# Expert products with the weights stationary and the rows moving, 128 columns wide

## What was changed

Gate and up exchange their operands: a 128x128 piece of the weights is the stationary operand and the tile's transposed rows, 128 wide, are the moving one. The results come with the hidden units on the partitions, four groups of 128 side by side in the same PSUM bank. Silu and the multiplication stay as they are, the transposes of their result and its PSUM bank fall away, and ScalarE and VectorE split the result out of SBUF. ScalarE waits for the down product of the tile before instead of for the transposes.

```diff
@@ scalar
-                        a.wait_ge(aT_ready, g + 1)
-                        a.activation(aT_hi[:, :, :], aT_p[:, :].rearrange("p (k c) -> p k c", k=KF), ACT.Copy)\
+                        a.wait_ge(prod_ready, g + 1)
+                        a.wait_ge(y_ready, g * 2 + 2)
+                        a.activation(aT_hi[:, :, :], prod[:, :].rearrange("p (k c) -> p k c", k=KF), ACT.Copy)\
                          .then_inc(a_hi, 1)
@@ vector
-                        v.tensor_tensor(aT_lo[:, :, :], aT_p[:, :].rearrange("p (k c) -> p k c", k=KF),
+                        v.tensor_tensor(aT_lo[:, :, :], prod[:, :].rearrange("p (k c) -> p k c", k=KF),
                                         aT_hi[:, :, :].bitcast(FP32), ALU.subtract).then_inc(a_ready, 1)
@@ tensor
-                            for k in range(KD):
-                                c = c0 + k // KC
-                                w = slice((k % KC) * F, (k % KC + 1) * F)
-                                if k % KC == 0:
-                                    pe.wait_ge(*split_count(e, c, False))
-                                mm = product(out_p[:, 0:F], xT_hi[:, k, :], xT_lo[:, k, :], w_hi[:, c, w],
-                                             w_lo[:, c, w], k == 0, k == KD - 1)
+                            for j in range(KF):
+                                for k in range(KD):
+                                    c = c0 + k // KC
+                                    w = slice((k % KC) * F + j * P, (k % KC) * F + (j + 1) * P)
+                                    if j == 0 and k % KC == 0:
+                                        pe.wait_ge(*split_count(e, c, False))
+                                    mm = product(out_p[:, j * P:(j + 1) * P], w_hi[:, c, w], w_lo[:, c, w],
+                                                 xT_hi[:, k, :], xT_lo[:, k, :], k == 0, k == KD - 1)
                             mm.then_inc(ready, 1)
                         transposes(g * 16 + 32)
                         down(g - 1)
-                        pe.wait_ge(prod_ready, g + 1)
-                        for j in range(KF):
-                            mm = pe.transpose(aT_p[:, j * P:(j + 1) * P], prod[:, j * P:(j + 1) * P], ident[:, :])
-                        mm.then_inc(aT_ready, 1)
```

More of the change, by code:

```diff
@@ L1497, in experts @@
         bank = [ctx.enter_context(nc.psum_tensor(f"e_bank{i}", [P, TOK], FP32)) for i in range(8)]
-        gate_p, up_p, aT_p, tp, yp = bank[0], bank[1], bank[2], bank[4:6], bank[6:8]
+        gate_p, up_p, tp, yp = bank[0], bank[1], bank[4:6], bank[6:8]
         raw_in, hi_ready, lo_ready = weights["raw_in"], weights["hi_ready"], sem("e_lo_ready")
@@ L1503, in experts @@
         act_ready, prod_ready = sem("e_act_ready"), sem("e_prod_ready")
-        aT_ready, a_hi, a_ready = sem("e_aT_ready"), sem("e_a_hi"), sem("e_a_ready")
+        a_hi, a_ready = sem("e_a_hi"), sem("e_a_ready")
         rows_in, x_at_set = sem("e_rows_in"), sem("e_x_at_set")
```

## The program it belongs to

```python
def _hier_moe(h, w_rg, b_rg, w_re, b_re, w_gate, w_up, w_down):
    ...
    order = jnp.argsort(eid)
    sizes = jnp.bincount(eid, length=N_EXPERTS).astype(jnp.int32)
    tok_s = tok[order]
    xs = xt[tok_s]
    a = jax.nn.silu(lax.ragged_dot(xs, w_gate, sizes)) * lax.ragged_dot(xs, w_up, sizes)
    ys = lax.ragged_dot(a, w_down, sizes) * weight.reshape(-1)[order][:, None].astype(h.dtype)
    out = jnp.zeros_like(xt).at[tok_s].add(ys)
    return out.reshape(B, L, D)
```

## The kernel as it stood

| | before |
|---|---|
| time, median of two runs | 4224.43 us |
| profiled execution | 4211.02 us, span 4209.0 us |
| granted TensorE clock | 0.99 |
| TensorE matmul busy, whole span | 4103.9 us (98%) |
| VectorE busy, whole span | 2045.3 us (49%) |
| ScalarE busy, whole span | 1423.7 us (34%) |
| GpSimd busy, whole span | 740.6 us (18%) |
| matmul records of gate and up | 3 x 1312 |
| matmul records of down | 3 x 664 |

### Its profile

One profiled execution on the slowest core, in us unless ns is written; L12 is line 12 of the kernel. 1 busy time (PEld: TensorE's weight loads), 2 busy tenths in 40 slices (PEclk: granted clock), 3 DMA queues, 4 the chain that ended last, 5 costly groups with the idle time before them and its releaser, 6 DMA issues. The chain is left out here.

```text
span 4209.0 us, 60644 instructions
## 1 busy us (share of the span) xinstructions
PE 4103.9 (98%) x20066; PEld 3411.4 (81%) x20067; DVE 2045.3 (49%) x3161; ACT 1423.7 (34%) x2510; POOL 740.6 (18%) x1020
## 2 busy tenths in 40 slices
PE   8999999999999999999999999599999999999997
PEld 7888888888888888888888888487888888888886
DVE  3554443443433433433433433577656566765664
ACT  2422311311311311311311311366555555655553
POOL 2000000001001000000000000234333333333333
PEclk9999999999999999999999999799999999999999
DMA  8786456455455455555555545577756466765562
GB/s 245 245 306 243 145 193 198 161 192 189 170 190 189 171 189 190 176 184 190 180 180 187 183 180 184 209 238 246 256 172 237 164 234 214 255 212 191 197 217 85
DMA packets 278468, 840.53 MB, mean 200 GB/s; under 512 B 47952, under 2 KB 99408, under 8 KB 226688
## 3 DMA queue, kind: packets, MB, share of 16 engines
q1 hardware_dynamic: 228400, 716.61, 50.0%
q0 software_dynamic: 49936, 121.90, 8.6%
HBM read 717.60 MB, written 178.45 MB: 213 GB/s over the span
## 5 line engine op out<-in xcount | busy, mean ns | idle before, releaser
L1095 PE MATMUL bank<-hT_hi,w_slot 128*128 128x512 f32 x2176 | 862.5, 396 | 8.7 <-DVE w_slot L883 7.2
L1097 PE MATMUL bank<-hT_hi,w_slot 128*128 128x512 f32 x2176 | 849.0, 390 | 0.0
L1096 PE MATMUL bank<-hT_lo,w_slot 128*128 128x512 f32 x2176 | 848.5, 390 | 0.0
L1727 PE MATMUL e_bank<-e_w_hi,e_xT_hi 128*128 128x512 f32 x1312 | 521.9, 398 | 14.2 <-DVE e_xT_lo L1653 12.2
L1729 PE MATMUL e_bank<-e_w_hi,e_xT_lo 128*128 128x512 f32 x1312 | 514.2, 392 | 0.0
L1728 PE MATMUL e_bank<-e_w_lo,e_xT_hi 128*128 128x512 f32 x1312 | 513.2, 391 | 0.0
L1658 DVE TENSOR_TENSOR e_w_lo<-e_raw,e_w_hi 128x1024 fp32r<-128x1024 f32 x384 | 443.9, 1218 | 115.4 <-ACT e_w_hi L1609 115.4
L1095 PEld LDWEIGHTS bank<-hT_hi,w_slot 128*128 128x128 f32 x2176 | 409.1, 188 | 106.6 <-issue 25.0
L1097 PEld LDWEIGHTS bank<-hT_hi,w_slot 128*128 128x128 f32 x2176 | 409.1, 188 | 87.3
L1096 PEld LDWEIGHTS bank<-hT_lo,w_slot 128*128 128x128 f32 x2176 | 409.6, 188 | 81.4
L1609 ACT ACTIVATE e_w_hi<-e_raw 128x1024 fp32r<-128x1024 f32 x376 | 366.2, 1053 | 0.0
(11 more groups left out here) (325 smaller groups left out, 6674.8 us busy)
## 6 DMA issues: line engine op xcount, KB each, us to landing
w_slot<-split_weights SPq DMA_DIRECT2D x353, 1024.0 KB, 4.8
e_raw<-in_w_exp_gate_dram SPq DMA_DIRECT2D x128, 512.0 KB
e_raw<-in_w_exp_up_dram SPq DMA_DIRECT2D x128, 512.0 KB
e_raw<-in_w_exp_down_dram SPq DMA_DIRECT2D x128, 512.0 KB
split_weights<-w_slot SPq DMA_DIRECT2D x50, 1024.0 KB, 5.7
h_rows<-h_rows SPq DMA_DIRECT2D x64, 512.0 KB, 7.6
x_rows<-in_x_dram SPq DMA_DIRECT2D x32, 512.0 KB, 5.4
raw<-in_w_in_dram SPq DMA_DIRECT2D x30, 512.0 KB, 6.9
```

Source lines behind the costliest of these rows:

```text
L1095: pe.matmul(out, hi, x_hi, start=first, stop=False)
L1096: pe.matmul(out, hi, x_lo, start=False, stop=False)
L1097: return pe.matmul(out, lo, x_hi, start=False, stop=last)
L1727: pe.matmul(out_p, hi, x_hi, start=first, stop=False)
```

## On the chip

The kernel now needs 19.2% more time.

| | before | after |
|---|---|---|
| time, median | 4224.43 us | 5028.07 us |
| ratio to before, 95% interval | | 1.1922 [1.1894, 1.1949] |
| span of the profiled execution | 4209.0 us | 5026.2 us |
| granted TensorE clock | 0.99 | 0.988 |
| TensorE matmul busy | 4103.9 us | 4936.0 us |

What follows compares the result with a forecast made beforehand. TensorE was taken to bound the expert tiles from 2700 us on. Gate and up from 10.9 to 21.1 us, less 0.43 us of transposes, gave +9.8 us a tile, +803 us for 82 tiles: 5,030 us, range 4,960 to 5,300.

Steps and rivals of the forecast that it cites:

- The size of the step: Gate and up products: 128 moving columns with a weight load each take 0.11 us, where 512 columns take 0.227 us.
- The sum: Experts stage: gate and up from 10.9 to 21.1 us, transposes 0.43 us less; +9.8 us a tile, +803 us for 82.
- That narrow products of this type might stream four times slower: Gate and up: 0.21 us a product, kernel about 6,700 us; one chance in four together with the falling clock.
- That the clock might fall: TensorE: granted clock falls as loads take half the array's time, about 6,700 us; one in four together with slow streaming.
- The other engines have slack: Experts stage: engines besides TensorE have slack; ScalarE's new wait ends about where its wait for the transposes ended.
- TensorE bounds the stage before: Experts stage before the change: TensorE bounds it, with 14.2 us idle before gate and up in 1,500 us.
- the strongest way to end not slower: Gate and up: loads overlap fully, products stay at 10.9 us a tile, saved transposes give 35 us: 4,190 us.
- The term for the transposes: Experts tiles: four transposes of the product go away, 0.43 us a tile, 35 us for 82 tiles.

## Review

### Why the prediction was right, and where a step of it failed

**The main cause: each product pays for loading 128 stationary columns.** Turning the operands made 192 products of 128 moving columns per tile out of 48 of 512, and each loads its own stationary 128x128 operand first. The timeline after shows one product every 0.111 us, before one every 0.227 us; so gate and up take 21.3 us a tile instead of 10.9, and the kernel 5028.07 us instead of 4224.43. Three runs show that the load sets the 0.111 us. With 64 stationary columns in place of 128 the step fell to 0.060 us and the kernel to 4227.86 us; with 256 moving columns it only rose to 0.120 us (5142.94 us); with 64 moving columns it stayed at 0.11 us wherever the clock was granted in full. At half the clock (1.2 GHz) it was 0.213 us, 256 cycles, two per stationary column. Load and columns one after the other, a cycle for each, would fit 0.111 us as well but would give 0.080, 0.160 and 0.080 us in those three runs. The Trainium skill, "TensorE: Matmul & The Clock Gate", section "LDWEIGHTS (loading the stationary operand)", gives a load the time of its columns divided by 1.2 GHz, 107 ns for 128; the trace agrees at the full clock (0.111 us) and shows twice that at half the clock. Its section "Back-to-back issue gap" says that load and matmul, pipelined, both set the spacing. The runs bear that out in so far as the load sets it at 64 and 128 moving columns and the columns at 512 (0.227 us); its figure for 128 columns is about 81 ns, and the 0.111 us measured here decides for this kernel.

**The size of the step: right.** The prediction had no row with this number type (F32R) at 128 columns. It took 0.11 us from eight float32 transposes and from plain float32 products of the routing, both 128 wide. Measured: 0.111 us.

**The sum: right.** Forecast were 21.1 - 10.9 - 0.43 = 9.8 us a tile and 803 us for 82 tiles, 5,030 us in all; measured were 5028.07 us, 804 us above the median of before, and 817 us between the two profiled spans. That it came within 2 us is partly luck: the kernel before itself took from 4201 to 4227 us in its runs, and terms that the sum did not have nearly cancel. The first tile at half the clock added about 20 us (192 x (0.213 - 0.111)); against it, the transposes gave back 44 us instead of 35, and the time in the stage without a matmul fell from 35 to 21 us. The other 17 us between the spans would be 0.001 us in each of the 15,744 products.

**That narrow products of this type might stream four times slower: no.** That was the prediction's costly case, 0.21 us for a product. The product took 0.111 us, and with twice the columns 0.120 us. The price of about 6,700 us that it set on this case is too high by its own terms: 192 x 0.21 us = 40.3 us a tile gives 4,224 + 82 x (40.3 - 10.9 - 0.43) = 6,600 us.

**That the clock might fall: hardly here, but the risk was real.** With 128 moving columns a full clock stayed full, and the mean was 0.988. But these products did not raise a low clock: it stood at 0.50 when the stage began and stayed there for the 41 us of the first tile's gate and up. With 512 columns in the kernel before it was back after about 4 us. With 64 moving columns and the same loads it fell to 0.50 for most of each tile, and the kernel took 6441.36 us.

**"The other engines have slack", and TensorE bounds the stage before: this step failed.** GpSimd had hardly any slack. In the 1,507 us of the experts stage of the kernel before it waited 398.3 us for the rows it gathers to land and 214.2 us for its scatters, but only 23.6 us for TensorE and 71 us for TensorE, VectorE and ScalarE together. Without these 71 us its chain of gathers and scatters is 17.5 us a tile, and TensorE's matmuls are busy for 17.9 us a tile (1,471.5 / 82): two paces that are nearly the same. With the four transposes alone taken from the kernel before, TensorE did 33 us less and the time stayed at 4213.25 us against 4213.89 (ratio 1.0002); with GpSimd's wait for its gathered rows to land taken out as well it was 4160.59 us (0.9874). What removing that wait gives by itself, with the transposes in place, was not measured. The prediction named 4,190 us as the strongest way to end not slower, the loads hidden and the 35 us of the transposes saved. The saving would not have come: with 512-wide products and no transposes the time did not move.

**The term for the transposes: its size about right, for a reason that holds only after the change.** With 28 us a tile TensorE alone sets the pace (GpSimd waited 959.5 us for it, before 23.6 us), and there the transposes cost 44 us when they were put back (5068.16 us, ratio 1.2027 against 1.1922), where the prediction had 35. Taking the same transposes from the kernel before gained nothing. The prediction subtracted them from a stage that TensorE did come to bound, through the extra 10 us a tile, so the sum was not hurt.

### What to carry to other kernels

Count stationary loads before turning a product's operands: here a product with 128 stationary columns took 0.11 us with 64 and with 128 moving columns, and 0.120 us with 256. So up to about 256 moving columns the load sets the pace, and a tile of 128 rows as the moving operand gives half of TensorE away (0.111 us, where a quarter of 0.227 is 0.057). Four transposes of 0.1 us each bought the 512-wide form cheaply. Before counting a saving on the busiest engine, look whether another engine waits for it at all: GpSimd, busy for 37% of the stage (557.8 of 1,507 us), waited nearly only for its own DMA, so it paced the stage as much as TensorE at 98%.

### What the runs showed of the hardware that was not expected

- Halving the moving columns from 128 to 64 behind the same 128-column loads made the kernel slower by 28% (5028.07 to 6441.36 us), since the granted clock went to 0.50 (1.2 GHz) during those products, with the matmul records covering all of the time. It came back to 1.00 within the 512-wide down product and fell again about 6 us after its end.
- The same clock of 0.50 outlasted 41 us of products with 128 stationary and 128 moving columns, also with the records covering all of the time (kernel after, 2700 to 2740 us), while such products kept a clock of 1.00 that they began with. With 256 or 512 moving columns, or with 64 stationary ones, the clock came back about 4 us after the first product of the stage.
- The step that the load sets scales with the granted clock: 0.111 us at 2.4 GHz and 0.213 us at 1.2 GHz with 128 stationary columns, whether 64 or 128 columns moved.
- Two products in a row with the same stationary operand each had a load in the trace of the kernel after: the two lines that use the high part of the weights have 5248 loads each, and the three lines have the same step.
